# Row squares, constant casts, two down products and a few constant products moved in a kernel of three transformer layers

**Profiler page.** The page is one execution under the profiler, slowest core; times in us unless marked ns, Lnnn a source line. Parts: engine busy times, 40 slices in busy tenths (PEclk is TensorE's granted clock), DMA queues, the critical chain, the costliest instruction groups (busy, mean ns, idle before and its releaser), DMA issues.

```text
span 1183.3 us, 21936 instructions
## 1 busy us (share of the span) xinstructions
PE 1161.7 (98%) x8694; PEld 1046.6 (88%) x8694; DVE 851.1 (72%) x1519; ACT 660.2 (56%) x1144; POOL 217.2 (18%) x135
## 2 busy tenths in 40 slices
PE   9999999999999999999999999999899999999997
PEld 8888889999888888798898899999799888999996
DVE  6997956745766766677787776767755577777776
ACT  4346556645544544565667555555755566555555
POOL 2030000201032322010011223231111201323230
PEclk9999999999999999999999999999999999999998
DMA  8433334535656565543344555565433443565651
GB/s 349 134 117 107 126 118 160 166 94 179 203 184 199 179 194 184 159 125 110 123 143 137 167 185 190 184 191 178 161 125 124 130 158 107 182 194 179 196 178 53
DMA packets 53253, 188.47 MB, mean 159 GB/s; under 512 B 5792, under 2 KB 7968, under 8 KB 52640
## 3 DMA queue, kind: packets, MB, share of 16 engines
q1 hardware_dynamic: 53152, 187.07, 49.1%
HBM read 186.00 MB, written 1.05 MB: 158 GB/s over the span
## 4 chain that ended last, share of the span: by engine, by line
PE 88%; DVE 6%; ACT 4%; issue 1%; DMA 0%; POOL 0%; ACTq 0%; DVEq 0%
PE banks L491 58%; PE banks L521 7%; PE banks L982 7%; PE banks L984 4%; DVE w_lo L1918 1%; PE banks L1059 1%; PE banks L1073 1%; ACT w_hi L1290 1%; PE banks L1039 1%; ACT arena L1752 1%; PE banks L612 1%; PE banks L1176 1%; PE banks L916 1%; PE banks L893 1%; DVE a_parts L1930 1%
## 5 line engine op out<-in xcount | busy, mean ns | idle before, releaser
L491 PE MATMUL banks<-a_parts,w_hi 128*128 128x256 f32 x2288 | 421.0, 285 | 3.3 <-DVE a_parts L1930 1.5
L1290 ACT ACTIVATE w_hi<-w_raw 128x1024 fp32r<-128x1024 f32 x313 | 329.0, 1052 | 157.6 <-PE banks L491 100.5
L491 PEld LDWEIGHTS banks<-a_parts,w_hi 128*128 128x128 f32 x2288 | 358.6, 191 | 12.2 <-issue 4.4
L2831 POOL TENSOR_TENSOR w_lo<-w_raw,w_hi 128x1024 fp32r<-128x1024 f32 x77 | 186.9, 2427 | 753.5 <-ACT w_hi L1290 753.5
L491 PE MATMUL banks<-a_parts,w_lo 128*128 128x256 f32 x1144 | 323.4, 283 | 0.0
L1918 DVE TENSOR_TENSOR w_lo<-w_raw,w_hi 128x1024 fp32r<-128x1024 f32 x236 | 290.8, 1234 | 38.3 <-ACT w_hi L1290 37.1
L491 PEld LDWEIGHTS banks<-a_parts,w_lo 128*128 128x128 f32 x1144 | 219.1, 192 | 0.0
L491 PE MATMUL banks<-w_hi,b_parts 128*128 128x512 f32 x416 | 130.7, 395 | 3.5 <-DVE b_parts L2558 3.1
L982 PE MATMUL banks<-b_parts,w_hi 128*128 128x512 f32 x352 | 125.2, 398 | 0.0
L1752 ACT ACTIVATE arena<-arena,pars 128x256 f32<-128x256 f32 x88 | 52.9, 601 | 120.7 <-DVE arena L2523 120.7
L491 PE MATMUL banks<-b_parts,w_hi 128*128 128x256 f32 x576 | 106.9, 287 | 0.8 <-DVE b_parts L2382 0.7
(11 more groups left out here) (423 smaller groups left out, 1528.0 us busy)
## 6 DMA issues: line engine op xcount, KB each, us to landing
w_raw<-in_weights SPq DMA_DIRECT2D x342, 512.0 KB, 3.4
arena<-in_mem SPq DMA_DIRECT2D x2, 1024.0 KB, 9.8
h<-in_x SPq DMA_DIRECT2D x1, 1024.0 KB, 6.1
early<-in_mem SPq DMA_DIRECT2D x1, 1024.0 KB, 14.9
out_h<-h SPq DMA_DIRECT2D x8, 128.0 KB, 2.0
cons<-in_cons SPq DMA_DIRECT2D x1, 546.0 KB, 8.6
arena<-in_late SPq DMA_DIRECT2D x1, 448.0 KB, 4.0
pars<-in_pars SPq DMA_DIRECT2D x1, 290.5 KB, 2.8
```

The costliest lines, as they stand in the source:

```text
L491: ins = mm(out, l, r, start=start and n == 0, stop=stop and n == 2, skip_group_check=check)
L1290: do(WHI[:, ring(n), :], RAW[:, n % RAW_SLOTS, :], ACT.Copy).then_inc(*inc("w_hi_made", ("w_hi", n)))
L2831: g.tensor_tensor(WLO[:, ring(n), :], RAW[:, n % RAW_SLOTS, :], WHI[:, ring(n), :].bitcast(F32), ALU.subtract).then_inc(*inc("w_lo_pool", ...
```

**Timings so far.**

| what | before |
|---|---|
| time, median of 3 runs | 1184.15 us (1183.84 to 1184.19) |
| profiled execution, time | 1185.06 us |
| profiled execution, span | 1183.3 us |
| granted TensorE clock, mean | 0.997 |
| TensorE busy (matmuls) | 1161.7 us, 98% |
| VectorE busy | 851.1 us, 72% |
| ScalarE busy | 660.2 us, 56% |
| GpSimd busy | 217.2 us, 18% |
| TensorE waits for low parts of FFN activations (line 2558) | 3.1 us in 4 waits |
| TensorE waits for the diagonal of row factors (line 2703) | 1.4 us in 1 wait |
| TensorE waits for scaled q and k (line 2106) | 1.3 us in 1 wait |

**Computes.**

```python
def rmsnorm(x, g):
    xf = x.astype(jnp.float32)
    y = xf * lax.rsqrt(jnp.mean(xf * xf, axis=-1, keepdims=True) + RMS_EPS)
    return (y * g.astype(jnp.float32)).astype(x.dtype)
...
def conv_ffn(h, w_up, conv_w, conv_b, w_down):
    S = h.shape[1]
    u = h @ w_up
    up = jnp.pad(u, ((0, 0), (CONV_WIDTH_2 - 1, 0), (0, 0)))
    c = conv_b
    for i in range(CONV_WIDTH_2):
        c = c + up[:, i:i + S] * conv_w[i]
    gate, val = c[..., :D_FF_2], c[..., D_FF_2:]
    return (jax.nn.silu(gate) * val) @ w_down
...
    for layer in range(DEPTH_2):
        n = layer // 2
        hn = rmsnorm(h, norm_mix_g[layer])
        if layer % 2 == 0:
            h = h + sb_moba_mixer(hn, positions, ab_w_in[n], ab_w_out[n])
        else:
            h = h + fox_mixer(hn, fox_w_in[n], fox_b_f[n], fox_w_out[n])
        h = h + memory_cross_attention(...)
        h = h + conv_ffn(rmsnorm(h, norm_ffn_g[layer]), ...)
    return rmsnorm(h, final_norm_g)
```

**Modification.** Down product 0 of each FFN is issued behind gate and up 2, together with down product 1, and the weight slots stream in that order. At tile 21 VectorE makes the low part of the activations before it splits the next weight slot. The row squares behind ffn1 are taken half by half, in four calls spread around the high parts of the next input, and the sums of halves are added on VectorE. The three casts to `FOX_SEL` move from behind the first scaled q to the end of ffn1. Ten products of a constant with itself stand ahead of the last transposes, seven before the first token tile and three before the second.

```diff
 def down_after(f):
 
-    return {0: (), NF - 2: (), NF - 1: (NF - 3, NF - 2)}.get(f, (f - 1,))
+    return {0: (), 1: (), 2: (0, 1), NF - 2: (), NF - 1: (NF - 3, NF - 2)}.get(f, (f - 1,))
...
-        ROW_SQ = area(256, D)
+        ROW_SQ = area(256, 2 * D)
...
             def rows_turned():
 
                 for tt in range(TT):
+                    for _ in range((7, 3)[tt]):
+                        mm(bank[(3, 7)[tt]][:, 0:P], ONES_D[:], ONES_D[:], start=True, stop=True)
...
+            def row_square(name, tt, half):
+
+                act.wait_ge(*at(("row_sum", name, tt, half)))
+                c = 2 * half + tt
+                do(ROW_SQ[:, 512 * c:512 * (c + 1)], VF[:, tt, 512 * half:512 * (half + 1)], ACT.Square, scale=1.0 / 32,
+                   accum_out=ROW_SMALL[:, c:c + 1]).then_inc(*inc("row_squares", ("row_sq", name, tt, half)))
...
                 if name in BY_ROWS:
                     v0 = SLOT[NEXT_V[tag_next], 0]
+                    ln_exp()
+                    for tt in range(TT):
+                        row_square(name, tt, 0)
                     for m in range(KD):
...
                         if m == 3:
                             ahead(v0)
+                    ahead(v0 + 1)
+                    for tt in range(TT):
+                        row_square(name, tt, 1)
                     ahead(v0 + 2)
-                    ln_exp()
-                    for tt in range(TT):
-                        row_stats(name, tt, RC[:, 0, tt:tt + 1], *([("rc", tag_next)] if tt else []))
+                    act.wait_ge(*at(("row_mean", name)))
+                    step(do(ROW_SMALL[:, 6:8], ROW_SMALL[:, 6:8], ACT.Ln, bias=eps_c))
+                    do(RC[:, 0, :], ROW_SMALL[:, 6:8], ACT.Exp, scale=-0.5).then_inc(*inc("rstd", ("rc", tag_next)))
                     ahead(v0 + 3)
...
                     if f == NF - 2:
                         ahead(s)
-                    if f < NF and down_after(f):
+                    if f < NF - 1 and down_after(f):
                         ahead(s)
                     s += len(down_after(f))
...
             ffn("ffn1", "f1", "mx1", "g2_mix1", conv=0)
+            for i in range(3):
+                r = slice(32 * i, 32 * i + 32)
+                v.tensor_copy(FOX_SEL[r, :], CONS[r, CON["ident"] + 32 * i:CON["ident"] + 32 * i + 16])
+            dve.wait_ge(*at(("row_sq", "ffn1", 1, 1)))
+            v.tensor_tensor(ROW_SMALL[:, 6:8], ROW_SMALL[:, 0:2], ROW_SMALL[:, 2:4], ALU.add).then_inc(
+                *inc("mx1_r", ("row_mean", "ffn1")))
             dve.wait_ge(*at(("rc", "mx1")))
...
             q_or_k("fox", 0)
 
-            for i in range(3):
-                r = slice(32 * i, 32 * i + 32)
-                v.tensor_copy(FOX_SEL[r, :], CONS[r, CON["ident"] + 32 * i:CON["ident"] + 32 * i + 16])
             step(v.tensor_copy(CB[0:96, 0, :], CQ[0:96, :]))
```

**Outcome.** The kernel now needs 0.6% more time.

The changed kernel takes 1191.81 us (median of 4, 1189.44 to 1192.76) against 1184.17 us (median of 4, 1183.84 to 1186.38) for the kernel before: a ratio of 1.006, 95% interval 1.0047 to 1.0072. It is slower by 7.6 us. The profiled execution has a span of 1189.6 us against 1183.3 us, 6.3 us more, and the two traces divide those 6.3 us almost without a rest. The other 1.3 us of the 7.6 lie between the executions: the profiled one of the kernel before took 0.9 us more than its median, that of the changed kernel 0.4 us less.

The account below looks back on a forecast made before the run. TensorE, busy 98% of the span with the chain of waits running through it, was taken as the bound; 7.6 + 1.0 - 1.9 - 0.9 = plus 5.8 us gave 1190 us, 8 times in 10 between 1185 and 1195.

Parts of the forecast that it names:

- The start: At the start of ffn1 and of ffn2: gate 3 comes at 1012.4 instead of 1008.6, plus 3.8 us, twice.
- The accumulators: Start of ffn1 and ffn2: gate 2 needs the accumulator of gate 1, freed 0.4 us after the low part.
- ffn0: The FFN without a convolution: it should not feel the later start of gate 3.
- The ends: End of ffn1 and ffn2: the weight part moved back ends about 0.5 us later, plus 1.0 us in all.
- The row factors: Behind ffn1: the 1.43 us wait before the row means is won, nearly all of it.
- The casts: Behind ffn1: about 0.5 us more is won, since the first cast probably still waits for GpSimd.
- The tail: Last transposes: they ran at half clock and save about 0.9 us at full clock.
- A fall of the clock in the new waits: In TensorE's new waits: a clock drop would add to the loss; no size given.

**Why the prediction was right.**

The forecast was 1190 us, 5.8 us more than before, as a sum of plus 3.8 us at the start of ffn1 and again of ffn2, plus 1.0 us at their ends, minus 1.9 us behind ffn1 and minus 0.9 us in the tail. The kernel took 1191.81 us, 7.6 us more.

Gate f, up f and down f stand for the products of tile f of an FFN, and ffn0, ffn1 and ffn2 for the three FFNs, the last two with a convolution. A weight slot must be split into a high part (on ScalarE) and a low part (on VectorE or GpSimd) before its product can run.

The main cause of the loss is that weight slots are split later. Down product 0, put off behind gate and up 2, left tile 1 without a call that splits the next slot, so ScalarE split the slot of down 0 only behind the activations of tile 1, VectorE after that, and the slot of gate 3 reached GpSimd later too. In the changed kernel TensorE waits 1.78 us ahead of down 0 and 1.79 us ahead of gate 3, and each of the two FFNs with a convolution needs 22.90 us instead of 19.38 us from its SiLU table load to gate 3: 3.52 us, twice. With the new order of products but the splits put back to their old places in the program both FFNs needed 19.38 us again and the kernel took 1184.04 us, where the kernel before took 1185.25 us beside it; with the new order of down products alone put into the kernel before, splits late, it took 1193.91 us.

- The start, forecast at 3.8 us each, measured 3.52 us. With the rows of the changed kernel's ffn2 shifted to the table load of the kernel before, down 0 started at 1004.41 (forecast 1004.4) and gate 3 at 1012.38 (forecast 1012.4); what was too much came from gate 3 before, which the forecast put at 1008.6 and the trace has at 1008.86. The steps were as told: gate 2 takes over the wait (1.17 us instead of 1.03 us, shifted from the low part to the accumulator), then down 0 waits for its slot (1.78 us), then gate 3 waits for GpSimd (1.79 us). The accumulators, which the forecast named first, turned out to cost next to nothing: with the splits put back that wait was still 1.18 us, and the stretch was no longer than before.
- ffn0, expected to feel nothing: from its first products to the norm behind it (275.33 to 495.10 before, 274.81 to 494.46 after) it took 219.77 and 219.65 us. The runs show this time; that the missing convolution is the reason was not tested.
- The ends, where the low part of the activations was moved ahead of a weight split, forecast at 0.5 us each: 0.53 us each. Both belong to the same product, so moving one ahead of the other did not help; it left VectorE idle for 0.48 us that the split used to fill. With the old order of down products and the low part back behind the split, the waits were 0.54 and 0.53 us, against 1.07 and 1.06 us with the low part moved.
- The row factors, forecast at nearly all of a wait of 1.43 us: the stretch from ffn1's last down product to the products behind the row factors became 1.67 us shorter. The casts, forecast at 0.5 us: the stretch from there to the mixer's first scores became 0.54 us shorter. Both are read from the two traces; no run took back either alone. The reason given, that the first cast left there would still wait for GpSimd, held: it ran 1.98 us and ended 0.16 us behind GpSimd's instruction. The Trainium skill, SBUF — State Buffer, section "SBUF: two separate sides", states that VectorE in a two-port mode and GpSimd take a shared port pair in turn, for a whole instruction, and that the loser blocks. The trace agrees with that rule, in that the same cast took 0.29 us with GpSimd idle; no row shows the mode in which the cast ran.
- The tail was mis-sized, at 0.9 us. The last transposes did shrink from 1.97 us at a granted clock of 0.50 to 1.09 us at 1.00, by 0.88 us; so they did in the three other kernels with the constant products (1.09 or 1.10 us), while with the new order alone, without these products, they took 1.70 us at 0.60. The last copy out of the banks ended 0.79 us earlier, counted from the last down product. The end of the kernel came only 0.45 us earlier: it lies 3.03 us behind that copy before and 3.37 us after, with the stores in that gap.
- A fall of the clock in the new waits was named and left out of the sum. In the profiled execution of the changed kernel it came once, at the start of ffn1, and cost 1.48 us (150.50 us became 151.98 us for the same 1068 products). Without it and the 0.62 us by which that execution was ahead before ffn1, the terms as measured make plus 5.4 us (2 x 3.52 + 2 x 0.53 - 1.67 - 0.54 - 0.45). So the mechanism was right, and the sum was right to 0.4 us, in part because 0.56 us too much at the start and 0.45 us too much won in the tail nearly cancel; that the medians lie 7.6 us apart has to do with the clock and the spread between executions, which the sum did not contain.

**What to carry to other kernels.**

Where the program's order on helper engines decides when operands are prepared, moving a product also moves the preparation that hangs on its place: hold the preparation's place in the program fixed when the order of products is changed, and count what each engine does between two landmarks. A wait that is removed by putting other work in front of it is only won if that work isn't bound to the same engine's next step; here TensorE's wait of 1.03 us for the low part of the activations came back as 1.17 us for an accumulator that VectorE frees next. And before two steps on one engine are swapped, see whether the same instruction waits for both: then only the end of the later one counts, and the order that fills idle time is the better one.

**What the runs showed of the hardware that was not expected.**

The clock of TensorE fell after one of two like sets of waits and not after the other, in one execution of the changed kernel. In ffn1 the waits ahead of gate 2, down 0 and gate 3 were 1.16, 1.77 and 1.81 us, in ffn2 1.17, 1.78 and 1.79 us. Windows around gate 3 of the changed kernel, ffn1 and then ffn2 (stretch, length, busy time of TensorE's matmuls and weight loads, VectorE, ScalarE and GpSimd, granted clock, DMA share, GB/s):

```profile
664.00:667.00 3.00, 1.19 (x7) 0.73 (x6) 2.52 (x3) 2.32 (x4) 2.44 (x1) 1.00 0.15 60
667.00:670.00 3.00, 3.00 (x18) 3.00 (x17) 2.09 (x2) 0.00 (x0) 0.00 (x0) 0.55 0.78 213
670.00:673.00 3.00, 3.00 (x24) 3.00 (x24) 0.99 (x3) 1.24 (x2) 0.00 (x0) 0.88 0.81 309
...
1012.00:1015.00 3.00, 1.29 (x6) 0.74 (x4) 2.42 (x3) 2.67 (x4) 2.44 (x1) 1.00 0.24 97
1015.00:1018.00 3.00, 2.92 (x24) 2.95 (x25) 2.48 (x3) 0.05 (x1) 0.00 (x0) 1.00 0.59 188
```

In ffn1 the granted clock fell to a mean of 0.55 over the next 3 us, near the lower level of 1.2 GHz; in ffn2 it stayed at 2.4 GHz. The rows before gate 3 are much alike, and what made the difference is not shown. The fall cost 1.48 us behind gate 3. With the new order of down products alone put into the kernel before, it came during the two down products of ffn1 (0.62 over 3 us) and cost nothing, since the wait for GpSimd behind them shrank from 1.79 to 0.68 us. How often such falls come is open: the changed kernel's four times spread by 3.3 us, but those of the kernel before by 5.1 us in 23 runs.

A fall also came in a stage that the change does not touch, between 115 and 150 us: with the new order alone the mean clock there was 0.90 and in each of the three other experiments 0.95, against 1.00 in the profiled executions of the kernel before and of the changed kernel. The row with the new order alone:

```profile
115.00:150.00 35.00, 34.60 (x228) 28.53 (x227) 28.45 (x64) 18.98 (x32) 1.41 (x2) 0.90 0.31 110
```

With the new order alone, ffn0 began at 277.73 us, in the kernel before at 275.33 us. What tips the clock there is open; it is why these spans are best compared from a landmark behind that stage.
